# Two weight slots interleaved by halves of the tokens at two passages of a transformer block, the second slot's weights in buffers of their own

## The diff under test

Slots S_MIX + 1 and S_F2I + 1 get their own buffers `xh` and `xl`. Each takes 8 KB of a partition, laid over the area of `ada_raw` in the feed-forwards; in the mixer `qS`, `kS`, `ct`/`ql` and parts of others lie over the same area. Their split is made ahead of the last output slot's split (`hi_ahead`, `lo_ahead`) and drops out of `carry_over`. PE runs both slots in turns of two steps, over both halves of the tokens, the second slot with 256 columns. `V_STEPS` is moved to the second slot's last three steps of half 1; in the second passage `next_sums` and `spread` are moved ahead of its last two steps. What is to write over `xh` and `xl` in the mixer waits until the slot that reads them is done: POOL's memsets and DVE's `kS` and `qS`.

```diff
-V_STEPS = {1: [("sums",)], 2: [("spread",), ("ada", 0), ("ada", 1)], 3: [...]}
+V_STEPS = {5: [("sums",), ("ada", 0), ("ada", 1), ("spread",)], 6: [("ada", 2), ("ada", 3)], 7: [("ada", 4), ("ada", 5)]}
...
+                xh = sb("xh", [P, SLOT], f32r, where=inner)
+                xl = sb("xl", [P, SLOT], f32r, where=inner)
...
+        AHEAD = {S_MIX + 1: 1, S_F2I + 1: 2}
+        def weights(n):
+            return (xh, xl) if n in AHEAD else (wh[n % 2], wl[n % 2])
...
-            pool.wait_ge(slot_used, S_MIX)
+            pool.wait_ge(slot_used, S_MIX + 2)
...
+            def hi_ahead(n):
+                act.wait_ge(raw_full[n % 2], landed[n])
+                nc.scalar.activation(xh[:], raw[n % 2][:], ACT.Copy).then_inc(ahead_hi, 1)
...
                 high(0, 2)
-                hi(last + 2)
                 high(0, 3)
...
                 first()
+                if not f:
+                    act.wait_ge(ada_step, 8)
+                    hi_ahead(S_MIX + 1)
                 hi(base_out + 11)
...
                 if kind == "spread":
+                    hi(S_MIX + 2)
                     root(2)
-                    hi(S_MIX + 2)
...
             load_root(1)
+            hi_ahead(S_F2I + 1)
             hi(S_MO + 4)
...
+            def lo_ahead(n):
+                dve.wait_ge(ahead_hi, AHEAD[n])
+                nc.vector.tensor_tensor(xl[:], raw[n % 2][:], xh[:].bitcast(fp32), ALU.subtract)
...
-                if early:
-                    lo(last + 2)
...
-                else:
-                    lo(last + 2)
...
                 if what == "qk":
                     if p:
                         dve.wait_ge(wk_free, WORK["S", 0, 1, TB - 1])
+                    if n == 0:
+                        dve.wait_ge(slot_used, S_MIX + 2)
                     nc.vector.tensor_tensor(kS[:], ps[:, b + 1, :], rstd[:], ALU.mult)
...
                     # pair_halves, half 0 of the tokens
+                    for j in range(KD):
+                        pe.wait_ge(a_ready, READY[pre] + j + 1)
+                        half_slot(base_in, 0, j, 6)
+                        if j == 5:
+                            half_spread(3, 5, 1)
+                        if j % 2:
+                            if j == 1:
+                                pe.wait_ge(ev_done, 8 * 1 + 8)
+                                pe.wait_ge(hid_ready, PLAIN[0])
+                            for u in (j - 1, j):
+                                half_slot(base_in + 1, 0, u, 2)
+                        if j == 3:
+                            half_sums(3, 5, 1)
+                    for j in range(KD):
+                        pe.wait_ge(a_ready, READY[pre] + 8 + j + 1)
+                        half_slot(base_in, 1, j, 6)
+                        if j % 2 and j < KD - 1:
+                            for u in (j - 1, j):
+                                half_slot(base_in + 1, 1, u, 2)
+                    for j in range(KD - 2, KD):
+                        norm(3 if j < KD - 1 else 5)
+                        half_slot(base_in + 1, 1, j, 2)
...
                     # mixer, slots S_MIX and S_MIX + 1
+                    if h == 0 and j == 5:
+                        half_spread(1, 5, 1)
+                    if j % 2 and (h == 0 or j < 4):
+                        if h == 0 and j == 1:
+                            pe.wait_ge(ev_done, 8)
+                        for u in (j - 1, j):
+                            half_slot(S_MIX + 1, h, u, 2)
                     if h == 0 and j == 3:
                         half_sums(1, 5, 1)
-                    elif h == 0 and j == 4:
-                        half_spread(1, 5, 1)
             last.then_inc(gate_mm, 1)
...
+            for j in range(4, KD):
+                for step in V_STEPS.get(j, ()):
+                    mixer_step(*step)
+                half_slot(S_MIX + 1, 1, j, 2)
```

More of the change, by code:

```diff
@@ L89 @@
          (1, "bg", {0: [("conv", 1)]})]
-V_STEPS = {1: [("sums",)], 2: [("spread",), ("ada", 0), ("ada", 1)], 3: [("ada", 2), ("ada", 3), ("ada", 4), ("ada", 5)]}
+V_STEPS = {5: [("sums",), ("ada", 0), ("ada", 1), ("spread",)], 6: [("ada", 2), ("ada", 3)], 7: [("ada", 4), ("ada", 5)]}
 WORK = {}
@@ L200, in program @@
                 ada_raw = sb("ada_raw", [P, 2, KD // 2, ADA], where=inner)
+            with ExitStack() as inner:
+                xh = sb("xh", [P, SLOT], f32r, where=inner)
+                xl = sb("xl", [P, SLOT], f32r, where=inner)
             sh = sb("sh", [P, 3, KD // 2, T // 2], f32r, where=phase)
@@ L309, in program @@
         rhi_done, rlo_done = sem("rhi_done"), sem("rlo_done")
+        ahead_hi = sem("ahead_hi")
         h7_done = sem("h7_done")
@@ L1741, in ffn @@
                 first()
+                if not f:
+                    lo_ahead(S_MIX + 1)
                 lo(base_out + 11)
@@ L1943, in _ @@
             lo(S_MO + 3)
+            lo_ahead(S_F2I + 1)
             lo(S_MO + 4)
@@ L2310, in half_slot @@
                 k = ORDER[j]
+                high, low = weights(n)
                 for c in range(2):
                     at = slice(k * CB + c * P, k * CB + (c + 1) * P)
-                    last = three(ps[:, banks + c, COLS[h]], (wh[n % 2][:, at], wl[n % 2][:, at]),
+                    last = three(ps[:, banks + c, COLS[h]], (high[:, at], low[:, at]),
                                  (ah[:, k, COLS[h]], al[:, k, COLS[h]]), j == 0, j == KD - 1)
@@ L2395, in pair_halves @@
                     pe.wait_ge(ev_done, 8 * 1 + 5)
-                    pe.wait_ge(lo_done, base_in + 1)
-                    for h in range(2):
-                        for j in range(KD):
-                            pe.wait_ge(a_ready, READY[pre] + 8 * h + j + 1)
-                            half_slot(base_in, h, j, 6)
-                            if h == 0 and j == 3:
-                                pe.wait_ge(ev_done, 8 * 1 + 6)
-                                half_sums(3, 5, 1)
-                        if h == 0:
-                            half_spread(3, 5, 1)
-                            pe.wait_ge(ev_done, 8 * 1 + 8)
-                            pe.wait_ge(hid_ready, PLAIN[0])
-                            pe.wait_ge(lo_done, base_in + 2)
-                        for j in range(KD):
-                            if h:
-                                norm(j)
-                            half_slot(base_in + 1, h, j, 2)
+                    pe.wait_ge(lo_done, base_in + 2)
+                    for j in range(KD):
+                        pe.wait_ge(a_ready, READY[pre] + j + 1)
+                        half_slot(base_in, 0, j, 6)
+                        if j == 5:
+                            half_spread(3, 5, 1)
+                        if j % 2:
[15 more added lines that the diff above has]
+                        half_slot(base_in + 1, 1, j, 2)
                 if f:
@@ L2540, in _ @@
             pe.wait_ge(ev_done, 6)
-            pe.wait_ge(lo_done, S_MIX + 1)
+            pe.wait_ge(lo_done, S_MIX + 2)
             pe.wait_ge(gw_lo, 1)
@@ L2560, in steps @@
                 def steps(k):
-                    for step in (during if n > 1 else V_STEPS).get(k, ()):
+                    for step in during.get(k, ()):
                         mixer_step(*step)
```

9 lines of the change are left out of this document (4 added, 5 removed).

## The computation

```python
def first_block(x, ...):
    h = swiglu(rmsnorm(x, norm_ffn1_pre[l]), w_ffn1_in[l], w_ffn1_out[l])
    x = x + FFN_RESIDUAL_SCALE * rmsnorm(h, norm_ffn1_post[l])
    h = mixer(rmsnorm(x, norm_mix_pre[l]), w_mix_in[l], conv_w[l], ...)
    x = x + rmsnorm(h, norm_mix_post[l])
    h = swiglu(rmsnorm(x, norm_ffn2_pre[l]), w_ffn2_in[l], w_ffn2_out[l])
    x = x + FFN_RESIDUAL_SCALE * rmsnorm(h, norm_ffn2_post[l])
    return x

def mixer(xn, w_in, ...):
    bg, cg, hc, q, k, v, o, ig, fg = jnp.split(xn @ w_in, split_points, axis=-1)
    ...
    # cumulative sums of the gates, then per chunk: exp of them times q.k, times v, divided
    ...
    return jnp.concatenate([y_conv, y_mlstm], axis=-1) @ w_out
```

## Baseline

| | us |
|---|---|
| median of three runs | 1550.21 |
| profiled execution, its time | 1549.34 |
| its span | 1547.7 |
| PE busy | 1518.8 (98%) |
| DVE busy | 1012.1 (65%) |
| ACT busy | 713.2 (46%) |
| POOL busy | 63.0 (4%) |
| mean granted TensorE clock | 0.996 |

### One profiled run, no edit

The page is one execution under the profiler, slowest core; times in us unless marked ns, Lnnn a source line. Parts: engine busy times, 40 slices in busy tenths (PEclk is TensorE's granted clock), DMA queues, the critical chain, the costliest instruction groups (busy, mean ns, idle before and its releaser), DMA issues.

```text
span 1547.7 us, 22818 instructions
## 1 busy us (share of the span) xinstructions
PE 1518.8 (98%) x8825; PEld 1332.5 (86%) x8825; DVE 1012.1 (65%) x1195; ACT 713.2 (46%) x1036; POOL 63.0 (4%) x107
## 2 busy tenths in 40 slices
PE   8999999999999999999999998999999999999998
PEld 6899998888888889899999887788888888888887
DVE  3888885766776647888886235678888765432243
ACT  5554444236565326544444224566666633312134
POOL 4000000002100002000000001000000000000001
PEclk9999999999999999999999999999999999999999
DMA  5333326751322322233333232222222132332321
GB/s 167 109 102 102 97 82 233 253 166 55 113 82 64 101 93 71 82 105 98 98 108 123 95 103 60 55 82 55 61 75 81 55 109 82 109 108 82 108 82 55
DMA packets 134909, 153.23 MB, mean 99 GB/s; under 512 B 3600, under 2 KB 123532, under 8 KB 134844
## 3 DMA queue, kind: packets, MB, share of 16 engines
q1 hardware_dynamic: 131676, 137.40, 28.0%
q0 software_dynamic: 3024, 14.88, 2.8%
q10 hardware_dynamic: 144, 0.04, 0.0%
HBM read 150.08 MB, written 2.23 MB: 98 GB/s over the span
## 4 chain that ended last, share of the span: by engine, by line
PE 92%; DVE 3%; ACT 2%; POOL 1%; issue 1%; DMA 0%; DVEq 0%; SPq 0%; POOLq 0%; ACTq 0%
PE ps L2204 20%; PE ps L2206 20%; PE ps L2205 20%; PE ps L2374 16%; PE ps L2379 8%; PE ps L2628 1%; PE ps L2528 1%; DVE al L1447 1%; PE ps L2638 1%; PE ps L2611 1%; PE ps L2637 1%; PE ps L2610 1%; POOL acc L670 1%; DVE tt L1435 0%; PE ps L2288 0%
## 5 line engine op out<-in xcount | busy, mean ns | idle before, releaser
L2204 PE MATMUL ps<-ah,wh 128*128 128x512 f32 (+1 forms) x1376 | 528.8, 384 | 9.9 <-DVE al L1447 5.8
L2206 PE MATMUL ps<-ah,wl 128*128 128x512 f32 (+1 forms) x1376 | 516.8, 376 | 0.0
L2205 PE MATMUL ps<-al,wh 128*128 128x512 f32 (+1 forms) x1376 | 516.1, 375 | 0.0
L2204 PEld LDWEIGHTS ps<-ah,wh 128*128 128x128 f32 x1376 | 260.1, 189 | 56.4 <-DVE al L1447 7.3
L2206 PEld LDWEIGHTS ps<-ah,wl 128*128 128x128 f32 x1376 | 259.3, 188 | 47.7
L2205 PEld LDWEIGHTS ps<-al,wh 128*128 128x128 f32 x1376 | 259.9, 189 | 42.4
L1352 DVE TENSOR_TENSOR wl<-raw,wh 128x2048 fp32r<-128x2048 f32 x55 | 126.0, 2290 | 187.2 <-ACT wh L754 186.8
L754 ACT ACTIVATE wh<-raw 128x2048 fp32r<-128x2048 f32 x56 | 107.0, 1911 | 214.9 <-PE ps L2206 211.3
L2374 PE MATMUL ps<-al,wh 128*128 128x256 f32 x576 | 141.3, 283 | 0.0
L2374 PE MATMUL ps<-ah,wh 128*128 128x256 f32 x576 | 141.3, 283 | 0.0
L2374 PEld LDWEIGHTS ps<-al,wh 128*128 128x128 f32 x576 | 110.6, 192 | 0.1
(11 more groups left out here) (383 smaller groups left out, 2307.1 us busy)
## 6 DMA issues: line engine op xcount, KB each, us to landing
raw<-in_w_ffn_in SPq DMA_DIRECT2D x74, 512.0 KB, 3.5
raw<-in_w_ffn_out SPq DMA_DIRECT2D x22, 1024.0 KB, 4.9
raw<-in_w_in SPq DMA_DIRECT2D x36, 512.0 KB, 5.2
raw<-in_w_in SPq DMA_DIRECT2D x14, 1024.0 KB, 5.7
ada_raw<-in_w_ada POOLq DMA_DIRECT2D x8, 1536.0 KB, 7.0
raw<-in_w_mix_in SPq DMA_DIRECT2D x10, 1024.0 KB, 5.1
raw<-in_w_ffn_in SPq DMA_DIRECT2D x7, 1024.0 KB, 5.4
raw<-in_w_mix_out SPq DMA_DIRECT2D x4, 1024.0 KB, 5.0
```

What stands on the lines that cost most here:

```text
L2204: nc.tensor.matmul(bank, w[0], m[0], start=start, stop=False, skip_group_check=shared)
L2205: nc.tensor.matmul(bank, w[0], m[1], start=False, stop=False, skip_group_check=shared)
L2206: return nc.tensor.matmul(bank, w[1], m[0], start=False, stop=stop, skip_group_check=shared)
```

## Timing with the edit

Change in run time: +0.51%.

| | before | changed |
|---|---|---|
| median, us (5 runs each, timed in turns) | 1550.21 | 1557.97 |
| lowest and highest | 1548.8 to 1552.29 | 1556.96 to 1559.95 |
| ratio, with its 95% interval | 1 | 1.0051 [1.0039, 1.0062] |
| profiled execution, its time | 1549.34 | 1556.96 |
| its span | 1547.7 | 1555.3 |

The changed kernel is slower by 0.51%, 7.8 us; its profiled execution is slower by 7.6 us. The page hardly shows it: the head and the engines' busy times of the changed kernel are

What follows compares the result with a forecast made beforehand. PE bounds the kernel (98% busy), with a hidden DVE chain 0.9 us from late; 6.2 first passage + 0.7 second + 1.7 clock = 8.6 us on 1550.21 gives 1558.8, predicted as 1558.6; range 1553.5 to 1562, own range 1556 to 1561.

Steps and rivals of the forecast that it cites:

- Removed waits, new wait of 0.7 us for banks 2 and 3, cover of half 1: First passage: PE loses 4.45 us of waits, gains one of 0.7; half 1's pieces in time with about 1 us cover.
- the rival with late pieces: First passage: half 1's pieces come too late, so PE still stands there; 1561 us or above, chance 0.10.
- The second slot ends at 408.6: First passage: the second slot ends at 408.6 instead of 411.74, with PE 3.1 us ahead.
- First hole 4.3, because of the low part and `mod_done`: Behind the first passage PE stands 4.3 us before slot S_MIX + 2, waiting for its low part and `mod_done`.
- The rival "faster": DVE's work behind the new wait fits under PE's; PE's first wait under 2.4 us; 1547.8 at best, chance 0.07.
- Second hole 5.0, q·k at 423.35: Four steps later PE stands 5.0 us for `qk_lo`; first product of q and k at 423.35 instead of 417.18.
- the step on the clock: PE's three waits of 4.3, 5.0 and 2.8 us can drop the clock to 0.5; a fall at the first costs little.
- One short fall of the clock, 1.7: Second and third waits together: one short clock fall taken, 1.7 us, with bounds 0 and 3.4.
- Second passage +0.7, third hole 2.8: Second passage: next slot begins 0.7 us later, at 630.0; PE stands 2.8 instead of 0.9 us at its end.
- the step by the clock rule: Both passages: activity releases the throttle, so spread holes of 1 to 2 us cost no clock; pushed together they do.
- `carry_over` at 0, upper end 0.3: Splits moved ahead of the last output slot cost ACT 1.9 and DVE 2.3 us, but `carry_over` 0, at most 0.3.
- The third hole's clock: End of second passage: a 2.8 us wait that may drop the clock, counted with the second wait at 1.7 us together.

Runs made afterwards that it cites:

- e3_busy: Changed kernel with 15 and 16 matmuls without use put into PE's two holes behind the first passage; 1558.07 us, 1.0054 of the kernel before.
- e4_low_first: Changed kernel with DVE making the low part of slot S_MIX + 2 ahead of the wait for slot S_MIX + 1; 1557.94 us, 1.0047 of the kernel before.
- e6_second_early: Kernel before with only the second passage changed, half 0's norm sums moved earlier and `half_spread` one step earlier; 1552.28 us, 1.0014.
- e9_product_later: Kernel with rebuilt first passage, `xh`/`xl` moved and old second passage; q·k product one step later, ACT's high part moved; 1546.77 us, 0.9982 of the kernel before.
- e11_wait_alone: Kernel before with only the added DVE wait: `kS` only when slot S_MIX + 1 is done; 1560.39 us, 1.0064.
- e5_moved: Changed kernel with `xh` and `xl` 12 KB further up and the two added waits dropped; 1557.51 us, 1.0049 of the kernel before.
- e2_second_only: Kernel before with only the second passage changed, the first as before; 1553.56 us, 1.0026.
- e10_best: `e9_product_later` with the second passage interleaved over half 0 only, half 1 as before; 1546.79 us, 0.9973 of the kernel before.

## Looking back

### Why the prediction came out as it did

The prediction was 1558.6 us with its own range of 1556 to 1561; the median is 1557.97. Its steps one by one:

- *Removed waits, new wait of 0.7 us for banks 2 and 3, cover of half 1.* The bracket reads 0.53, with 0.16 for the pipeline 0.69. The pieces of half 1 are all in time; the rival with late pieces is out.
- *The second slot ends at 408.6.* Its last three matmuls start at 407.31; with 0.36 for these and 0.57 for the earlier start that is 408.24. PE was 3.5 us ahead, not 3.1.
- *First hole 4.3, because of the low part and `mod_done`.* 4.15 + 0.16 = 4.31, released by `gmod`. The rival "faster" had its point of decision here, under 2.4 us; it is out.
- *Second hole 5.0, q·k at 423.35.* q·k came at 422.34, with the 0.57 at 422.91. The place fits to 0.4 us; the bracket shows 2.27 because the fallen clock filled the rest, as the step on the clock said ("costs little, since PE arrives at the second with 5.0 us in hand"). `e3_busy` shows this: with the clock at 1.00, q·k stands where it stood.
- *One short fall of the clock, 1.7.* In this execution 1.36 behind q·k by the marks, 1.23 by `e3_busy`. The bounds of 0 and 3.4 were too narrow: in `e4_low_first` the way from q·k to E·v is 14.63 us against 12.16 before, 2.5 more with a low stretch of 6.8 us, and the fall at the third hole adds 1.6, some 4 us together.
- *Second passage +0.7, third hole 2.8.* +0.61 and 2.65 + 0.16 = 2.81.

What failed:

- *"The holes that were spread as 1 to 2 us had cost no clock, and pushing them together does"*, the step by the clock rule. It was read off one execution. Behind 1.83 us at 385.13 in `e6_second_early` the clock fell, in code where nothing was changed, and q·k came 0.69 us later; behind 1.64 us at 597.92 in `e9_product_later` it fell too, and the passage took 1.35 us longer. The old holes do cost clock, in some executions. Longer ones may cost it more often (four traces of seven against one of four, below), which is too few to give a rate. The rule itself, that activity releases the throttle (the Trainium skill, "TensorE: Matmul & The Clock Gate", Part 1), fits all falls seen here, and `e3_busy` shows the hold at 1.00 with PE kept at work. What doesn't follow is a length under which a hole is free. The reading of two falls in the trace before also left out a third low stretch, from 1545.6 to the end; PE has no work there, and it costs nothing.
- *No step for `V_STEPS` as a cause.* The 9.3 us were laid to the wait alone. `e11_wait_alone` bears the price out (9.28), but `e5_moved` shows that without it most of the loss would still have come: the spread, moved to the sixth step, brings `rstd` 4.35 us later than before. The sum was unharmed, since the later of the two counts, but a reader of it would have removed the wait and won nothing.
- *`carry_over` at 0, upper end 0.3.* The copy of bank 7 is late in the second passage: 0.29 in the bracket, 0.45 by the marks, and 0.43 in `e2_second_only`. The term was over its upper end.
- *The third hole's clock* was counted in one lump with the second's. In `e2_second_only` the third hole alone brought a fall of 1.6 us, and that kernel's median is 3.9 us above the one before, where the sum has 1.0 and no fall. Some 1.2 us of it lie in the falls after 953, which vary; how much of the median is chance of that sort is not settled.

So the mechanism held in the two waits and in the fall that the sum counts, with a second cause unseen behind the first wait, and the sum was 8.6 us against 7.6 in the profiled execution: the wait's term was 0.4 too high and the fall's 0.3; the start, 0.57 earlier, was no part of the sum; bank 7, 0.45, was missing. That the median lies as near as it does is in part luck: the misses have both signs, and the falls of the clock differ from execution to execution. The four others of the changed kernel took 1.0 to 3.0 us more than the profiled one, at a mean granted clock of 0.991 to 0.993 against 0.994.

### What to carry to other kernels

A buffer laid over memory that the next stage writes turns its last reader into a gate for that stage's first write; so before laying it there, read what is queued behind that write, in how long a chain, and how far that chain now is from being late (here 0.9 us for 14 us of DVE's work). When two orders are merged, keep what the other engines wait for in its old place in time, not in its old place in the list: it was the norm's spread, moved back with the slot, that made the wait's removal worth nothing. And where a merged loop runs both halves, merge only the half in which the producer is slow: the second half's interleaving filled no hole and took away the work that had covered the chain behind it.

### What the runs showed of the chip that was not expected

The length of PE's idle time does not settle whether the clock falls behind it. It fell behind holes of 1.64 us (`e9_product_later`, 597.92), 1.83 (`e6_second_early`, 385.13) and 2.64 (`e2_second_only`, 629.87), and not behind 1.66 (before, 601.71), 1.83 (`e11_wait_alone`, 385.03) and 2.65 (changed, 636.87). Of the seven kernels traced with the hole of about 2.6 us ahead of the 512-column slot the clock fell in four; of the four with the hole of about 1.8 us in the first passage, in one; of the five with the hole of about 1.65 us in the second, in one. The clock stayed low for either about 3.4 us, which cost 1.2 to 1.6 where PE was what the rest waited for, or about 7 us, which cost 2.8; where another engine set the time, as behind the first hole of the changed kernel, it cost nothing. Executions of one kernel differ by steps of about that size: of nine executions of `e10_best` four lie between 1545.5 and 1545.6 us and four between 1546.8 and 1547.6. That these steps are falls of the clock fits the sizes, but only one execution of each kernel was traced.
